# First cached rows turned in the prompt heads, a norm in two parts, and sampled values picked by VectorE

### What does this kernel compute?

```python
def diff_sample(q, k, v, l=l, lam=lam, lam_init=lam_init, subln=subln):
    pk = cache_diff_k[l][page_table].reshape(db, past, 2 * DIFF_HEADS, DIFF_HD)
    pv = cache_diff_v[l][page_table].reshape(db, past, DIFF_HEADS, 2 * DIFF_HD)
    k_all = jnp.concatenate([pk.astype(k.dtype), k], axis=1)
    v_all = jnp.concatenate([pv.astype(v.dtype), v], axis=1)
    return diff_attention(q, k_all, v_all, pos_s, k_pos_s, lam, lam_init, rel_bias, subln)
...
def diff_attention(q, k, v, q_pos, k_pos, lam, lam_init, rel_bias, subln_w):
    ...
    p = jax.nn.softmax(s, axis=-1)
    a = p[:, :, 0] - lam * p[:, :, 1]
    o = jnp.einsum('bhqk,bkhe->bqhe', a, v.astype(jnp.float32))
    o = rmsnorm(o, subln_w) * (1.0 - lam_init)
    return o.reshape(b, nq, DIFF_V_W)

def mem_attention(q, mk, mv):
    b, nq = q.shape[:2]
    s = jnp.einsum('bqhd,bkhd->bhqk', q, mk).astype(jnp.float32) * (MEM_HD ** -0.5)
    p = jax.nn.softmax(s, axis=-1)
    o = jnp.einsum('bhqk,bkhd->bqhd', p, mv.astype(jnp.float32))
    return o.reshape(b, nq, MEM_W)
```

### Which lines change?

Three things are changed. First, the transposed keys of the even sequences get a tile of their own (`KT0`) that lives from the prompt stage on. VectorE turns the first even sequence's keys at the end of the prompt heads, SyncE loads its half of the next even keys there, and ScalarE issues its own halves of the next keys ahead of and behind the first queries, before its first gate tick, where they stood behind the ticks. Second, the values of a pair are no longer picked by 8 matmuls against a constant (two passes each): TensorE transposes them into two banks and VectorE adds the two halves of each head with four small reductions, one pair later in its list. The load of the constant and ScalarE's copy go. Third, in the memory-cache stage the norm of four heads is cut in two, `refine` and `apply`. `refine` stands between the two halves of the second group's transposes, and `apply` behind the probabilities; the last norm stands whole behind the last probabilities.

```diff
@@ -1401,6 +1401,9 @@
                         for c in range(2):
                             sp.dma_start(outs[c][0][:, :, ds(i * (2 * P) + b * P, P)], KV[:, b, c, 0:2, :]).then_inc(kv_stored[b], 16)
                             sp.dma_start(outs[c][1][:, ds(i * (2 * P) + b * P, P)], KV[0:NEW, b, c, 2, :]).then_inc(kv_stored[b], 16)
+                        if i * 2 + b == last:
+                            sp.wait_ge(cache.kT_ready, after(2))
+                            cache.load_keys(sp, 1, 0, (0, 1))
                         gates.sp(sp, TICKS_DIFF[1])
                 wait_states_stored(sp)
                 for b in range(2):
@@ -1495,6 +1498,8 @@
                     rows.move(dve, (q,))
                 with dve.Fori(6, DIFF_HEADS) as h:
                     head(h)
+                wait_states_stored(dve)
+                cache.turn(dve, 0, 0, cache.KT0[:])
 
             @block.tensor
             def _(pe):
...
 class PagedCache:
 
 
-    def __init__(self, nc, G, st, KP, VP):
+    def __init__(self, nc, G, ctx, st, KP, VP):
         A = G["A"]
         self.pages = st.sb("pages", [1, DEC_BATCH * N_PAGES], I32)
         self.KP, self.VP = KP, VP
         self.page_table = A["page_table"].rearrange("(o b) g -> o (b g)", o=1)
         self.k = A["cache_diff_k"][0].rearrange("n (E e) (q m) d -> n q e E (m d)", E=4, q=4)
         self.v = A["cache_diff_v"][0].rearrange("n t m d -> n t (m d)")
-        (self.pages_loaded,) = st.sems("pages_loaded")
+        self.KT0 = ctx.enter_context(nc.sbuf_tensor("diff_k_T_even", [P, DIFF_HEADS, PAST], F32, side="right"))
+        self.pages_loaded, self.kT_ready = st.sems("pages_loaded", "k_T_ready")
         self.k_loaded, self.v_loaded = (st.sems(f"{w}0", f"{w}1") for w in ("k_loaded", "v_loaded"))
 
     def load_table(self, sp):
@@ -1566,6 +1572,12 @@
             for q in quarters:
                 queue.dma_start(self.KP[32 * q:32 * q + 32, s, g, :].rearrange("p (E c) -> p E c", E=4),
                              self.k[page, q]).then_inc(self.k_loaded[s], 16)
+
+    def turn(self, dve, i, s, out):
+        dve.wait_ge(self.k_loaded[s], after(i * 128 + 128))
+        for g in range(N_PAGES):
+            dve.transpose(out[:, :, g * P:(g + 1) * P].rearrange("p c (E e) -> p E c e", E=4),
+                          self.KP[:, s, g, :].rearrange("p (E c i) -> p E c i", E=4, i=32)).then_inc(self.kT_ready, 1)
 
     def load_values(self, sp, i, s):
         for g in range(N_PAGES):
@@ -1585,18 +1597,17 @@
     with ExitStack() as ctx:
         st = Stage(nc, G, ctx, "ds")
         KP, VP, k_loaded, v_loaded = cache.KP, cache.VP, cache.k_loaded, cache.v_loaded
-        KTT = st.sb("k_T", [P, 2, FT, PAST])
+        KTT, kT_ready = (cache.KT0, st.sb("k_T_odd", [P, FT, PAST])), cache.kT_ready
...
@@ -1611,11 +1622,9 @@
                         cache.load_values(sp, i, s)
 
                 gates.sp(sp, TICKS_DIFF_SAMPLE[0])
-                load_keys(1, 0)
                 load_keys(1, 1)
                 gates.sp(sp, TICKS_DIFF_SAMPLE[1])
                 load_values(0)
-                sp.dma_start(pick[:], C["pick_diff"]).then_inc(pick_loaded, 16)
                 kv_dram = G["S"]["mem_T"].rearrange("(c h) p t -> h p c t", c=2)
                 for i in range(DEC_BATCH // 2):
                     for s in range(2):
@@ -1633,7 +1642,7 @@
 
             @block.scalar
             def _(act):
-                def queries(i):
+                def queries(i, before_gates=None):
                     act.wait_ge(scores_done, after(i))
                     for q in range(4):
                         part = slice(32 * q, 32 * q + 32)
@@ -1642,10 +1651,10 @@
                             act.activation(QB[part, :, 4 * m:4 * m + 4, at:at + DEC_SEQ],
                                            QP[part, 4 * m:4 * m + 4, i * 8:i * 8 + 8].rearrange("p f (s t) -> p s f t", s=2),
                                            ACT.Copy, scale=DIFF_HD ** -0.5).then_inc(q_ready, 1)
+                    if before_gates:
+                        before_gates()
                     for s in range(2):
                         gates.act(act, TICKS_DIFF_SAMPLE[s])
-                        if i == 0:
-                            load_keys(1, s)
 
                 def load_keys(i, s):
                     act.wait_ge(kT_ready, after((i - 1) * 4 + s * 2 + 2))
@@ -1663,18 +1672,16 @@
                             load_keys(i + 2, s)
                         gates.act(act, TICKS_DIFF_SAMPLE[3] // 2)
                     act.wait_ge(o_done, after(i + 1))
-                    act.wait_ge(picked, after(i))
+                    act.wait_ge(v_turned, after(i))
                     act.activation(O[:, 0:512], PS[:, 0, :], ACT.Copy).then_inc(values_act, 1)
                     gates.act(act, TICKS_DIFF_SAMPLE[4])
-                    act.wait_ge(picked, after(i + 1))
-                    act.activation(OD[:, 0:FT, ds(i * 8 + SEQ, 8)], PS[:, 5, 384:384 + ROWS].rearrange("p (h c) -> p h c", h=FT),
-                                   ACT.Copy).then_inc(o_ready, 1)
                     gates.keep_pair(act)
 
                 rows_.wait(act)
                 act.wait_ge(cache.pages_loaded, after(16))
+                load_keys(1, 0)
                 act.wait_ge(zeroed, after(1))
-                queries(0)
+                queries(0, before_gates=lambda: load_keys(1, 1))
                 for i in range(DEC_BATCH // 2 - 1):
                     attend(i)
                 attend(DEC_BATCH // 2 - 1, False)
@@ -1687,11 +1694,8 @@
             def _(dve):
                 def turn_keys(i):
                     dve.wait_ge(scores_done, after(i))
-                    for s in range(2):
-                        dve.wait_ge(k_loaded[s], after(i * 128 + 128))
-                        for g in range(N_PAGES):
-                            dve.transpose(KTT[:, s, :, g * P:(g + 1) * P].rearrange("p c (E e) -> p E c e", E=4),
-                                          KP[:, s, g, :].rearrange("p (E c i) -> p E c i", E=4, i=32)).then_inc(kT_ready, 1)
+                    for s in range(2) if i else (1,):
+                        cache.turn(dve, i, s, KTT[s][:])
 
                 def attend(i, more=True):
                     dve.wait_ge(scores_done, after(i + 1))
@@ -1704,6 +1708,8 @@
                     dve.tensor_scalar(nmx[:], mx[:], -1.0, None, ALU.mult).then_inc(soft, 1)
                     if more:
                         turn_keys(i + 1)
+                    if i:
+                        pick_values(i - 1)
                     dve.wait_ge(exps, after(i + 1))
                     dve.reciprocal(rec[:], sums[:]).then_inc(soft, 1)
                     dve.wait_ge(soft, after(i * 4 + 3))
@@ -1727,15 +1733,26 @@
                         dve.wait_ge(aT_ready, after(i * 6 + 3 + 2 * b))
                         dve.tensor_tensor(at, at, turned[:, b, :, 1, :], ALU.add).then_inc(aT_ready, 1)
                     dve.wait_ge(o_done, after(i + 1))
+                    dve.wait_ge(v_turned, after(i))
                     dve.tensor_copy(O[:, 512:1024], PS[:, 1, :]).then_inc(values_dve, 1)
+
+                def pick_values(i):
+                    dve.wait_ge(v_turned, after(i + 1))
+                    heads = OD[:, 0:FT, i * 8 + SEQ:i * 8 + SEQ + 8].rearrange("p (q o) (s t) -> p o q s t", o=2, s=2)
+                    for o in range(2):
+                        bank = PS[:, 2 + o, :]
+                        for s in range(2):
+                            both = bass.AP(bank.tensor, bank.offset + o * 16 + s * 64, [list(bank.ap[0]), [132, 4], [1, DEC_SEQ], [32, 2]])
+                            dve.tensor_reduce(heads[:, o, :, s, :], both, AX.X, ALU.add).then_inc(o_ready, 1)
 
                 dve.memset(QB[:], 0.0).then_inc(zeroed, 1)
                 turn_keys(0)
                 for i in range(DEC_BATCH // 2 - 1):
                     attend(i)
                 attend(DEC_BATCH // 2 - 1, False)
+                pick_values(DEC_BATCH // 2 - 1)
                 dve.wait_ge(new_done, after(1))
-                dve.wait_ge(o_ready, after(DEC_BATCH // 2))
+                dve.wait_ge(o_ready, after(2 * DEC_BATCH))
                 dve.tensor_tensor(OD[:, 0:FT, SEQ:T], PS[:, 4, 0:FT * NEW].rearrange("p (h t) -> p h t", h=FT), OD[:, 0:FT, SEQ:T], ALU.add)
 
             @block.tensor
...
@@ -1764,7 +1781,6 @@
                     gates.pe(pe, TICKS_DIFF_SAMPLE[2])
                     pe.wait_ge(probs, after(i + 1))
                     pe.wait_ge(aT_ready, after(i * 6))
-                    pe.wait_ge(o_ready, after(i))
                     for g in range(2):
                         pe.transpose(PS[:, 5, g * P:(g + 1) * P], PN[:, g * P:(g + 1) * P], ident[:])
                     pe.transpose(PS[0:NEW, 5, 2 * P:3 * P], PN[:, PAST:PAST + NEW], ident[:]).then_inc(p_turned, 1)
@@ -1780,15 +1796,13 @@
                                                  VP[:, s, g, w * 512:(w + 1) * 512], start=True, stop=True, skip_group_check=True)
```

(41 more changed lines are left out.)

### What does the profiler show before the change?

How to read it: one execution, slowest core, us unless ns; L and a number is a source line. 1 busy time by engine, 2 the same in 40 slices (tenths; PEclk the granted TensorE clock), 3 DMA queues, 4 the chain that set the end, 5 groups by cost and what they waited for, 6 DMA issues and landing times.

```text
span 2956.1 us, 51815 instructions
## 1 busy us (share of the span) xinstructions
PE 2903.8 (98%) x20719; PEld 2719.0 (92%) x20719; DVE 1876.7 (63%) x2630; ACT 1238.2 (42%) x1421; POOL 1025.0 (35%) x560
## 2 busy tenths in 40 slices
PE   8999999999999999999999999999999999999998
PEld 7999999888988899999999999999999888888887
DVE  5544444466532355656588998887775677777676
ACT  5332323355534543344444544555454333333333
POOL 0000000145655510033288889777773011111000
PEclk9999999999999999999999999999999999999999
DMA  6755445676797756679688999999999788888794
GB/s 223 232 170 170 159 156 168 191 238 203 210 256 228 230 178 212 225 201 193 138 199 208 258 242 259 259 291 299 299 264 368 280 328 299 329 321 296 259 267 142
DMA packets 474802, 698.12 MB, mean 236 GB/s; under 512 B 46229, under 2 KB 375381, under 8 KB 447102
## 3 DMA queue, kind: packets, MB, share of 16 engines
q1 hardware_dynamic: 398110, 548.61, 61.1%
q10 hardware_dynamic: 67328, 80.48, 10.4%
q0 software_dynamic: 9216, 67.11, 6.2%
HBM read 628.98 MB, written 63.72 MB: 234 GB/s over the span
## 4 chain that ended last, share of the span: by engine, by line
PE 48%; DMA 1%; DVE 1%; issue 0%; ACT 0%; ACTq 0%; DVEq 0%
PE banks L2937 8%; PE banks L2935 8%; PE banks L2936 8%; PE banks L2879 8%; PE banks L2872 7%; PE banks L2873 7%; PE banks L2908 2%; DMA peer_area<-in_peer_u_dram 1%; DMA u<-in_peer_u_dram 0%; PE banks L2892 0%; DVE peer_keys_T_and_hot_rows L3270 0%; DVE peer_uT L3152 0%; DVE peer_area L3140 0%; DVE peer_keys_T_and_hot_rows L3265 0%; ACTq L2785 0%
## 5 line engine op out<-in xcount | busy, mean ns | idle before, releaser
L2984 POOL TENSOR_TENSOR peer_uT_low<-peer_uT,peer_uT_high 128x1024 fp32r<-128x1024 f32 x256 | 615.9, 2429 | 191.7 <-ACT peer_uT_high L3011 190.8
L1221 POOL TENSOR_TENSOR gate_low<-gate_raw,gate_high 128x512 fp32r<-128x512 f32 x192 | 256.1, 1355 | 763.6 <-ACT gate_high L1174 748.3
L2872 PE MATMUL banks<-x_high,peer_uT_high 128*128 128x256 f32 x2048 | 491.5, 282 | 0.0
L2873 PE MATMUL banks<-x_low,peer_uT_high 128*128 128x256 f32 x2048 | 487.2, 280 | 0.0
L2873 PEld LDWEIGHTS banks<-x_low,peer_uT_high 128*128 128x128 f32 x2048 | 385.1, 188 | 0.0
L2872 PEld LDWEIGHTS banks<-x_high,peer_uT_high 128*128 128x128 f32 x2048 | 384.9, 188 | 0.2
L281 PE MATMUL banks<-x_low,win_high 128*128 128x288 f32 x1200 | 321.9, 296 | 0.0
L280 PE MATMUL banks<-x_high,win_high 128*128 128x288 f32 x1200 | 321.7, 297 | 0.0
L249 ACT ACTIVATE win_high<-win_raw 128x2048 fp32r<-128x2048 f32 x83 | 159.0, 1915 | 336.5 <-DVEq L241 335.5
L3011 ACT ACTIVATE peer_uT_high<-peer_uT 128x1024 fp32r<-128x1024 f32 x256 | 260.4, 1054 | 52.3 <-DVE peer_uT L3152 51.8
L3152 DVE STREAM_TRANSPOSE peer_uT<-u 128x1024 f32<-128x1024 f32 x192 | 234.1, 1231 | 71.7 <-DMA u<-in_peer_u_dram 52.7
(11 more groups left out here) (456 smaller groups left out, 6351.8 us busy)
## 6 DMA issues: line engine op xcount, KB each, us to landing
win_raw<-in_w_in_dram SPq DMA_DIRECT2D x38, 2048.0 KB, 8.2
u<-in_peer_v_dram SPq DMA_DIRECT2D x64, 1024.0 KB, 5.6
peer_area<-in_peer_v_dram SPq DMA_DIRECT2D x64, 1024.0 KB, 5.7
u<-in_peer_u_dram SPq DMA_DIRECT2D x196, 256.0 KB, 5.7
gate_raw<-in_w_in_dram SPq DMA_DIRECT2D x96, 512.0 KB, 6.8
u<-in_peer_u_dram ACTq DMA_DIRECT2D x188, 256.0 KB, 6.5
w_raw<-in_w_up_ret_dram SPq DMA_DIRECT2D x8, 2048.0 KB, 9.2
w_raw<-in_w_out_dram SPq DMA_DIRECT2D x8, 2048.0 KB, 8.5
```

Of the source, the lines that this page charges most:

```text
L1221: pool.tensor_tensor(self.low[:, p % 2, c, :, :], self.raw[:, p % 4, :, c * P:(c + 1) * P], self.high[:, p % 2, c, :, :], ALU.subtract).th ...
L2872: pe.matmul(out, UH[:, c, k, :], XH[:, k, 0:DENSE], start=(k == 0), stop=False)
L2873: pe.matmul(out, UH[:, c, k, :], XL[:, k, 0:DENSE], start=False, stop=False)
L2984: pool.tensor_tensor(UL[:, m % 2, part, :], UT[:, m % 2, part, :], UH[:, m % 2, part, :], ALU.subtract).then_inc(low, 1)
```

### How fast was the old version?

| | before |
|---|---|
| median of three runs | 2951.86 us |
| the profiled execution's own time | 2957.92 us |
| its span | 2956.1 us |
| TensorE (PE) busy | 2903.8 us (98%) |
| VectorE (DVE) busy | 1876.7 us (63%) |
| ScalarE (ACT) busy | 1238.2 us (42%) |
| GpSimd (POOL) busy | 1025.0 us (35%) |
| the norm's four VectorE steps, mean of one (x2 each): L1855, L1857, L1859, L1862 | 1.35, 1.36, 2.33, 2.31 us |
| span 833 to 860 us: PE busy, granted clock | 22.90 us, 0.94 |
| span 1005 to 1040 us: PE busy, granted clock | 28.12 us, 0.90 |

### What was expected?

TensorE, 98% busy, was taken to bound the kernel. Norm 8.2, values 3 and keys 0 sum to 11 us off 2951.9, rounded up to 2941.5 us for small new waits, range 2936 to 2949.5.

### Faster or slower?

The edit saved 0.50% of the run time.

The changed kernel takes 2939.48 us (median of five runs, 2937.70 to 2941.18) against 2951.86 us for the kernel before (by now also five runs, with the same median and extremes). The ratio is 0.9950 with a 95% interval of 0.9939 to 0.9961. That is 12 us faster by the medians and 11.5 to 18 us by the interval; by either it is faster by more than 0.2%.

A forecast was written before the change was run, and what follows sets the result against it.

The forecast's parts named there:

- a stall that never came: Sampled stage: ScalarE's key loads delay its gate split to 827 to 828, TensorE newly waits 3.5 to 4.5 us.
- the norm's wait: Memory-cache stage: TensorE's 5.5 us wait for turned keys behind VectorE's whole norm, counted as won in full.
- The norm: Memory-cache stage: splitting the norm of four heads wins 5.5 + 1.7 + 1.0 = 8.2 us.
- 1.7 us for slow score products: Memory-cache stage: 16 score matmuls after the wait take 3.63 us, the same 16 later 1.92 us.
- 1.0 us of slowness behind: Memory-cache stage: an estimated further 1 us of slowness in the gate tick behind the score matmuls.
- The two steps between the transposes: Memory-cache stage: only the norm's first two steps, 2.7 us, precede the later transposes, under a gate tick of about 3.2 us.
- The 2.7 us for slowness: Memory-cache stage: the 1.7 us for slow score matmuls together with the 1.0 us in the tick behind.
- The sampled values: Sampled stage: eight transposes (about 1.1 us) replace sixteen pick matmuls (1.85 us); four times 0.75 wins 3 us.
- The cached keys: Sampled stage: the 4.1 us wait goes but a new stall replaces it; a wash, 3 us won to 3 us lost.
- The strongest way to the other side: ScalarE's late split, SyncE's late gate loads and the norm's second half cost 5 us each, clock drops: 2957 us.

### Why was the prediction right, and where it was wrong?

**The main cause.** The largest single part of the gain, about half of it, comes from the memory-cache stage, where TensorE no longer waits 5.5 us for turned keys behind VectorE's norm of four heads. Before, VectorE did the whole norm (1.36 + 1.36 + 2.33 + 2.30 us) ahead of the second group's transposes, and TensorE waited 5.5 us and then ran at half clock for another 5.7 us. With the norm in two parts alone the wait is 1.2 us, no half-clock stretch is left in that stage, the stage takes 40.4 us instead of 47.3 us, and the kernel has a ratio to the kernel before of 0.9973 (0.9961 to 0.9984), 8 us (5.4 us by the medians). With only that undone, the ratio of the change goes from 0.9950 to 0.9972, the 5.5 us wait returns and the stage takes 46.1 us. The transposed values and the early keys together keep 8.3 us in that run (ratio 0.9972, 0.9963 to 0.9982).

**The total.** 2941.5 us was forecast, 2939.5 us was measured: 10.4 us less against 12.4 us less. That the sum came so near is in part luck: the early keys were entered as nothing won because of a stall that never came, the norm's wait was put too high, and what the values do to the clock was not seen.

**The norm, forecast at 8.2 us: right in its mechanism, one term too large.** It was made of the 5.5 us wait, taken to go whole, 1.7 us for slow score products (3.63 us against 1.92 us for 16) and 1.0 us of slowness behind. Alone it measured 8 us (4.7 to 11.5); its stage became 6.9 us shorter. The mis-sized term is the wait. The two steps between the transposes were put at 2.7 us, under a gate tick of 3.2 us; they took 2.29 + 2.33 = 4.6 us, so 1.2 to 1.3 us of waiting stayed and 4.3 us of the 5.5 were won. The 1.36 us of a step had been read where none of GpSimd's subtractions was under way at its start. In the new place each step begins while one is, and takes 0.9 to 1.0 us longer. The 2.7 us for slowness were right: what is left of the 6.9 us is 2.6 us, for 5.7 us at half clock behind the wait. With the whole norm put back into the change it was 1.5 us for 3.0 us. The Trainium skill ("TensorE: Matmul & The Clock Gate", "HAM oscillation — how this bites in real kernels") tells of waits behind which the next products start throttled, at a cost of the throttled time times one half. The trace agrees on both in this stage. At the end of the sampled stage it does not: there a stretch came without such a wait, and 4.7 us of it cost 1.4 us.

**The sampled values, forecast at 3 us: right, with one effect missed.** Eight transposes take 1.03 to 1.09 us where the 16 pick products took 1.85 us, and VectorE's four additions (0.44 us) stand where nothing waits for them. Alone this part measured 0.9987, 3.8 us (1.5 to 6.5), which holds the forecast. The prediction did not see that the stretch of 6.8 us at half clock at the end of the sampled stage goes with the pick products. It stands in all three traced kernels that have them, and in the four with transposes it is gone or, once, half as long. Between the kernel with only the norm in two parts and the one with only the values transposed, the sampled stage and the memory heads behind it differ by 4.0 + 1.4 us.

**The cached keys, forecast as a wash: a wrong step, whatever the time says.** The prediction said that ScalarE, busy with key loads, would come to its next gate split (the making of a high half) only near 827, that TensorE wanted that split at 823.6, and that a new wait of 3.5 to 4.5 us would take back the 4.1 us won. ScalarE came to its splits at 828.10, even later, and no such wait appeared: TensorE began its scores at 827.2 as in the kernel before. (With only the norm put back whole TensorE did wait for this split, for 0.5 us, so it comes with little to spare.) The split that had stood at 822.75 was not for the tick that began at 823.6 but for the one after the scores. ScalarE works up to two ticks ahead, not one, because the high halves have two buffers and both were full when the stage began. The error was to read the start of a split as its deadline. With the keys' part alone the kernel measured 0.9991 (0.9979 to 1.0002), 2.7 us: by time this part cannot be told from nothing. Its trace shows the 4.1 us gone and 1.9 + 1.5 + 0.7 us of other waits in the stage. The changed kernel shows the same: its sampled stage takes 102.0 us, and 102.1 us where only the values are transposed. The wait for the second pair's keys, 2.8 us there, is 0.2 us in the change, and a wait of 2.3 us for ScalarE's copy of the gate sums stands in its place. So a wash is what the stage shows, but other waits give the gain back and not the stall that was forecast. The early issues feared as the cost are needed once SyncE's half is moved. With ScalarE's loads put back behind its gate ticks and all else changed, the odd keys were turned 8.8 us later, TensorE waited 7.8 us, and the kernel lost 7.7 of its 14.8 us (0.9976, 0.9967 to 0.9985). The whole part alone had won 2.7 us, and the sampled stage was longer with its half (106.5 us) than with none of it (102.1 us).

**The strongest way to the other side** did not come either: the norm's second half, now behind the last probabilities, held nothing, for the wait ahead of the up projection is 1.9 us in both kernels.

**What stays open.** In the changed kernel TensorE waits 3.6 us for ScalarE's copy of the gate sums in the sampled stage (1.7 us before), the longer time here:

```profile
872.10 0.71 ACT L1180 ACTIVATE gate_out<-banks 128x288 f32<-128x288 f32 x2 [2.63 <-DMA gates_T<-gate_out]
...
872.57 0.40 PE L1235 MATMUL banks<-x_high,gate_high 128*128 128x288 f32 x1 [2.35 <-ACT gate_out L1180]
```

ScalarE had itself waited 2.63 us for the store of the gates before. Whether the key loads in the same queues delay that store was not tried. The gain of 4.4 us in the prompt's memory heads between the two profiled executions is partly that one execution: kernels with only the norm in two parts or only the early keys, in which those heads are as before, pass them in 73.3 us, the profiled kernel before in 76.3 us, the change in 71.9 us. And what the early keys add to the time, 2.7 us alone, has no place in the traces that was found. A stretch of 3.4 us at half clock at the start of the up projection stands in five of the seven traced kernels and neither in the change nor in the change with ScalarE's key loads put back. From its first to its sixteenth product that projection takes 6.0 us before and 4.4 us in the change. No part alone took this stretch away, and why all together do was not tried.

### What carries over to other kernels?

When work on one engine stands ahead of something TensorE needs, cut it at a point where its result is not yet wanted and let only a short piece go first; budget that piece at the duration it has beside the other engines in its new place (4.6 us, not 2.7 us), and ask whether a row's length belongs to the instruction or to what another engine does at its start. Before calling an instruction late, find its deadline: count the buffers between it and its reader, since one that runs early in the trace says nothing of when it is due. When a load is split over two queues, its data are whole only when the later half lands; moving one half alone made this kernel's sampled stage longer (106.5 us against 102.1 us with neither moved).

### What did the runs show of the hardware beyond what was expected?

- The half-clock stretches between 820 and 1070 us measured 3.4 or 6.8 us each. Most began inside a wait of TensorE or up to 2.8 us behind one, the waits being 1.9 to 7.8 us long; but in the three kernels with pick products one began, with no wait longer than 0.9 us near it, among the products with 8 and 32 columns at the end of the sampled stage. A wait of 1.9 us ahead of the up projection was followed by a stretch in five kernels and by none in two.
- Half clock cost half of the time that TensorE worked at it in the memory-cache stage (2.6 us for 5.7 us, 1.5 us for 3.0 us), and less at the end of the sampled stage (1.4 us for 4.7 us).
- A tensor_tensor or scalar_tensor_tensor of 128x1152 on VectorE took 1.35 or 1.36 us when none of GpSimd's subtractions was under way at its start, even when one began 0.18 us later, and 2.26 to 2.36 us when one was. A subtraction begun during such a step took up to 2.4 us instead of the 1.29 us that is its median. The two engines look as if they took turns at these instructions.
- Key loads issued by ScalarE at 830.53 were first used at 842.38, 11.9 us later, and those issued from 825.37 on in the changed kernel at 833.56, 8.2 us later.
